# Storing the gate rows from ScalarE's queue instead of SyncE's in a hybrid encoder layer

### Which function is being tuned?

```python
def encoder_layer(x, mem, ...):
    h = rms_norm(x, g_mix)
    proj = h @ w_in
    qa, ka, va, qb, kb, vb, qm, gate_logits = jnp.split(proj, split_at, axis=-1)
...
    oa, _ = banded_attention(...)                # branch A
    ob = dilated_attention(qb, kb, vb, ...)      # branch B
    om = memory_attention(qm, mk, mv)            # branch M
    branches = jnp.stack([oa, ob, om], axis=2).astype(x.dtype)         # (N, S, 3, 512)
    y_br = jnp.einsum('nsbc,bcd->nsbd', branches, w_branch)            # (N, S, 3, 1024)
    gates = jax.nn.sigmoid(gate_logits.reshape(n, s, 3, 1024) + b_gate)
    x = x + jnp.sum(gates * y_br, axis=2) @ w_out
    h2 = rms_norm(x, g_mlp)
    return x + jnp.square(jax.nn.relu(h2 @ w_up)) @ w_down
```

### What does the change do?

The store of gate k is issued from ScalarE's queue, ahead of the tanh of gate k+2 and behind the wait for VectorE's result k that is already there. The last two are issued behind the last tanh, after a wait for the last result. SyncE keeps the loads and the other stores.

```diff
+        def act_store_gate(k):
+            kk, c, t = G_ORDER[k]
+            ac.dma_start(out=GT[4 * kk + c][:, t * TT:(t + 1) * TT], in_=gob[k % NGO][:]).then_inc(s_go[k % NGO], 16)
+
         def act_gate(k):
             kk, c, t = G_ORDER[k]
             j = 4 * kk + c
             ac.wait_ge(s_g, k + 1)
             if k >= 2:
                 ac.wait_ge(s_sig, k - 1)
+                act_store_gate(k - 2)
             ac.activation(out=tgb[k % 2][:], in_=bank[k % 2][:, :], func=AF.Tanh, scale=0.5,
                           bias=par[:, P_HALFB + j:P_HALFB + j + 1]).then_inc(s_tanh, 1)
 
-        def sp_gate(k):
-            kk, c, t = G_ORDER[k]
-            sy.wait_ge(s_sig, k + 1)
-            sy.dma_start(out=GT[4 * kk + c][:, t * TT:(t + 1) * TT], in_=gob[k % NGO][:]).then_inc(s_go[k % NGO], 16)
-
...
                     for _ in range(fillG[i]):
                         act_gate(kf)
                         kf += 1
+                        if kf == 192:
+                            ac.wait_ge(s_sig, 192)
+                            act_store_gate(190)
+                            act_store_gate(191)
...
-            kf, ks = 0, 0
             for i in range(STEPS):
                 for si in load_at.get(i, ()):
                     sp_load_tile(si)
...
-                if i < NI + LAG:
-                    for _ in range(fillG[i]):
-                        kf += 1
-                        while ks < kf - 2:
-                            sp_gate(ks)
-                            ks += 1
-            while ks < 192:
-                sp_gate(ks)
-                ks += 1
```

### What does the profiler show before the change?

The page is one execution under the profiler, slowest core; times in us unless marked ns, Lnnn a source line. Parts: engine busy times, 40 slices in busy tenths (PEclk is TensorE's granted clock), DMA queues, the critical chain, the costliest instruction groups (busy, mean ns, idle before and its releaser), DMA issues.

```text
span 2948.9 us, 44569 instructions; the slowest of 8 cores (2923.2 to 2948.9 us)
## 1 busy us (share of the span) xinstructions
PE 2564.5 (87%) x13515; PEld 1229.9 (42%) x13780; DVE 1384.7 (47%) x2213; ACT 1275.2 (43%) x2190; POOL 376.6 (13%) x303
## 2 busy tenths in 40 slices
PE   6889999995888879988894788876799999999998
PEld 3444333332444335544552344433244444444443
DVE  5666567774666335655564566642031231231221
ACT  5666666664777656576564122222020120120220
POOL 2111000000000001331233544430000000000000
PEclk9999999997999989999997899988899999999999
DMA  6446322224223367646774676649511011011010
GB/s 148 130 129 115 77 71 72 72 72 118 78 69 83 116 177 202 176 137 199 178 192 138 211 261 219 227 135 191 88 72 72 1 72 60 13 72 40 33 58 29
DMA packets 283331, 339.07 MB, mean 115 GB/s; under 512 B 34400, under 2 KB 244576, under 8 KB 280544
## 3 DMA queue, kind: packets, MB, share of 16 engines
q1 hardware_dynamic: 251344, 293.73, 31.3%
q0 software_dynamic: 31760, 42.47, 9.8%
HBM read 251.74 MB, written 126.88 MB: 128 GB/s over the span
## 4 chain that ended last, share of the span: by engine, by line
PE 73%; ACT 8%; issue 6%; DVE 5%; DMA 5%; another core or an unknown queue 1%; POOL 1%; SPq 0%; ACTq 0%; DVEq 0%; POOLq 0%
PE p_b L1479 15%; PE p_b L1467 15%; PE p_b L349 11%; PE p_b L994 9%; PE p_b L1317 6%; PE p_b L1330 4%; PE p_b L572 4%; PE p_b L363 2%; PE p_b L1090 2%; ACT t_E L681 1%; DMA t_wt<-w_in 1%; DVE t_cpb L447 1%; ACT t_lnb L402 1%; ACT t_lnb L405 1%
## 5 line engine op out<-in xcount | busy, mean ns | idle before, releaser
L349 PE MATMUL p_b<-t_hT,t_wt 128*128 128x512 bf16 x2063 | 493.8, 380 | 16.7 <-DVE t_hT L418 9.6
L1489 ACT ACTIVATE t_rl<-p_b 128x512 f32<-128x512 f32 x256 | 152.8, 597 | 753.7 <-PE p_b L1467 750.3
L1479 PE MATMUL p_b<-t_wdn,t_upT 128*128 128x512 bf16 x2007 | 447.6, 383 | 35.4 <-DMA t_wdn<-w_down 18.7
L1467 PE MATMUL p_b<-t_h2Tt,t_wup 128*128 128x512 bf16 x2007 | 443.0, 380 | 36.8 <-DMA t_h2Tt<-sH2T 31.2
L994 PE MATMUL p_b<-t_hT,t_wt 128*128 128x512 bf16 x1474 | 353.6, 384 | 21.6 <-ACT t_tgb L1004 11.9
L1501 DVE TENSOR_TENSOR t_upT<-t_rl 128x512 bf16<-128x512 f32 x256 | 177.2, 692 | 306.9 <-ACT t_rl L1489 306.9
L1479 PEld LDWEIGHTS p_b<-t_wdn,t_upT 128*128 128x128 bf16 x2048 | 200.9, 98 | 282.1 <-issue 46.0
L1467 PEld LDWEIGHTS p_b<-t_h2Tt,t_wup 128*128 128x128 bf16 x2048 | 200.6, 98 | 277.8 <-issue 37.7
L349 PEld LDWEIGHTS p_b<-t_hT,t_wt 128*128 128x128 bf16 x2112 | 197.3, 98 | 256.6 <-issue 44.3
L1509 DVE TENSOR_TENSOR t_x<-p_b,t_x 128x512 f32<-128x512 f32 x64 | 44.2, 691 | 432.8 <-PE p_b L1479 432.8
L994 PEld LDWEIGHTS p_b<-t_hT,t_wt 128*128 128x128 bf16 x1536 | 143.9, 99 | 165.2 <-issue 27.2
(11 more groups left out here) (128 smaller groups left out, 3074.2 us busy)
## 6 DMA issues: line engine op xcount, KB each, us to landing
y<-t_x SPq DMA_DIRECT2D x16, 2048.0 KB, 6.6
sGT<-t_gob SPq DMA_DIRECT2D x192, 128.0 KB, 5.2
t_gT<-sGT SPq DMA_DIRECT2D x8, 3072.0 KB, 17.7
t_wt<-w_in POOLq DMA_DIRECT2D x17, 1024.0 KB, 13.5
t_xt<-x SPq DMA_DIRECT2D x32, 512.0 KB, 7.5
t_x<-x SPq DMA_DIRECT2D x8, 2048.0 KB, 9.1
t_x<-y SPq DMA_DIRECT2D x8, 2048.0 KB, 7.7
sVB<-t_vst SPq DMA_DIRECT2D x24, 512.0 KB, 3.0
```

The lines of the kernel that those rows point to most:

```text
L349: i = te.matmul(a[:, :], lhsT=w[:, kc, u.col:u.col + 128], rhs=src[:, kc, :], start=(kc == 0), stop=(kc == 7))
L1467: ins = te.matmul(bank[u % 3][:, :], lhsT=wup[:, kc, c * 128:(c + 1) * 128], rhs=h2Tt[t % 2][:, kc, :], start=(kc == 0), stop=(kc == 7))
L1479: ins = te.matmul(bank[4 + half][:, :], lhsT=upT[:, c, s * 128:(s + 1) * 128], rhs=wdn[:, c, half * 512:(half + 1) * 512], start=(c == 0), ...
L1489: ac.activation(out=rl[u % 2][:], in_=bank[u % 3][:, :], func=AF.Relu).then_inc(s_rl, 1)
```

### What were the times without the change?

| quantity | us |
|---|---|
| measured time, three runs: median (lowest to highest) | 3240.69 (2954.66 to 3247.04) |
| profiled execution, its own time | 2949.91 |
| span of its slowest core, which the rows show | 2948.9 |
| spans of the eight cores | 2923.2 to 2948.9 |
| TensorE busy | 2564.5 (87%) |
| VectorE busy | 1384.7 (47%) |
| ScalarE busy | 1275.2 (43%) |
| GpSimd busy | 376.6 (13%) |
| gate store, from issue to landing, median | 5.2 |

### Did it help?

The edit hardly moved the run time (+0.31%).

Over 7 runs each, the changed kernel's median is 2962.16 us against 2954.66 us; the ratio is 1.0031 with a 95% interval of 1.0016 to 1.0046, that is 9.2 us (4.7 to 13.6) of 2954.66. Some executions of either kernel, with a die at a lower clock, lie 200 us and more above these; the ratios, and the means over executions further down, leave them out. The profiled execution took 2959.9 us; the slowest core's span is 2958.8 us (2948.9 before), and the mean of the eight spans rose from 2937.2 to 2950.5 us.

The account below looks back on a forecast made before the run. TensorE was taken to set the pace in the 1080 to 1610 us stage, busy 463.16 of 530 us. Terms of +7 - 4, about +3 us, against the lowest measured 2954.66 us gave 2958 us, range 2944 to 2985 us.

Parts of the forecast that it names:

- An issue costs ScalarE as much as SyncE, 64 us in all: In branch B's stage, 192 store issues at SyncE's median 333 ns add 64 us to ScalarE, 393 of 530 us.
- The strongest rival: An issue blocks ScalarE about 1 us or longer, filling the stage; kernel near 3020 us, over 2% slower; chance 0.10.
- In the steady stretches this hides: In branch B's stage, ScalarE's 2.05 us per gate fits the 2.76 us period; TensorE waits only for the tanh two gates back.
- The waits for the tanh grow by a fifth, 2 us: TensorE's 11.9 us of waits for ScalarE's tanh in branch B's stage grow in proportion to ScalarE's work per gate, some 2 us.
- Each closing burst of Ln and Exp loses 0.5 us, 4 us in all: Each of eight closing bursts on ScalarE has one or two issues more, about 0.5 us each, 4 us in all.
- The ring of six buffers holds, 1 us: Stores leave 5.5 us later and land after 5.3 us; VectorE needs the buffer after 16.5 us; rare late landings cost 1 us.
- rare late landing (up to 25.2 us): The exception to the ring of six holding: a store landing taking up to 25.2 us, counted as 1 us.
- SyncE's loads gain up to 4 us: No longer behind sigmoid waits, loads gain at most 2.0 us of TensorE's key waits and some 2 us ahead of the merge.

### Why was the prediction right on the size of the issue and wrong that it hides?

**Outcome.** I forecast 2958 us, 3 us more than before, too little to be told from no change, in a range of 2944 to 2985 us. Measured were 2962.16 us against 2954.66 us, a ratio of 1.0031 with an interval of 1.0016 to 1.0046, so 9.2 us (4.7 to 13.6). The time lies in the range and within 2%, but the loss is three times the forecast one and clear of what the measurement is uncertain by.

**The main cause.** The store's issue stands between the end of a gate's matmuls and its tanh, and in the tiles of dilation 16 that tanh is on TensorE's path: behind it VectorE scales and shifts, copies the numerators of branch B into their buffer Nacc, and TensorE's next matmuls wait for the bank that this copy frees. TensorE's waits for these copies grew from 11.9 to 18.9 us, and branch B, from its first to its last exp, from 506.7 to 520.2 us (means of the cores). With the same stores issued ahead of the wait for the gate's matmuls these waits were 9.8 us and branch B took 511.5 us; with the issue behind the tanh it took 511.1 us. So about 9 of the 13.5 us are the place of the issue, and 5.7 of these lie in the dilation-16 tiles, where the chain was read; for the other 3 the path was not followed. With the stores left on SyncE's queue and only a small transfer (16 rows of 1 KB) issued from that place branch B took 515.9 us, 9.2 us more than before (7.5 us by the mean span of several executions). With each store issued in two halves, 1.01 us of issue instead of 0.33, it took 539.3 us.

**An issue costs ScalarE as much as SyncE, 64 us in all.** Right: 326 ns at the median, 192 times, 63 us. The strongest rival, an issue that blocks ScalarE for 1 us and more, did not come; the longest on the slowest core took 502 ns, on any core 987 ns. When I forced 1 us by the halves, the kernel was 1.1% slower, not the 2% and more that the rival gave.

**"In the steady stretches this hides."** This is the step that failed. The prediction compared ScalarE's work, 2.05 us a gate, with a period of 2.76 us and let the issues of the steady stretches vanish in the rest, at nothing in its sum, as if the queue had the whole period to choose from. It has not: the issue was put behind the wait for the gate's last matmul, where ScalarE was idle, and delays everything in line behind it by its full length: 2.7 us in the first eight tiles of dilation 16, 0.34 us each, for an issue of 0.33 us. The prediction followed the tanh only to TensorE's gate two further on, not to VectorE's copies behind it. Of the 176 steps of branch B (one exp each), those of dilation 4 kept the rule: from step 24 to 56 the changed kernel lost 0.7 us. In the 16 tiles of dilation 16 it lost 6.6 us (2.7 and 3.9), and only 0.9 us with the issue moved ahead of the wait. Not all of the 3.9 us is the chain: 1.9 us of it fall on steps 93 to 96, where VectorE waits for the first half's output to land, and 1.5 us of these stay with the issue ahead. The sign was in the profile before: TensorE waited 11.2 us in 13 places for the copies into Nacc, 8.6 us of it in one place and the others about 0.2 us each, and I left that row out. Those 0.2 us say that the copies were on its path already, with nothing to spare; in the changed kernel they are near 0.57 us, and the row is 18.0 us.

**The waits for the tanh grow by a fifth, 2 us.** Right, as far as it went: on average of the cores they grew from 10.9 to 12.8 us, and were 11.0 us with the issue moved ahead of the wait. Set against each other, the two slowest cores (11.9 and 12.0 us) hide it, as they are not the same core. But it was the smaller row: the waits for the Nacc copies, left out, grew by 7.0 us.

**Each closing burst of Ln and Exp loses 0.5 us, 4 us in all.** Not borne out in this form. In the last stretch with such bursts, from step 116 to the end, the changed kernel lost 2.9 us, the kernel with the issue ahead 2.2 us, and the one with only the small extra transfer in the same place 0.6 us. TensorE's waits for the exp did grow there, from 1.7 to 4.5 us, but to 3.9 us with the issue ahead and to only 2.3 us with the small transfer. So the place of the issue explains little of it.

**The ring of six buffers holds, 1 us.** Right, and better than that: VectorE waited 2.3 us for landings before and 0.3 us after, on average of the cores. The "rare late landing (up to 25.2 us)" was a misreading: that figure is a 3 MB load of the merge, which the same line counts; the longest store of that core took 11.4 us. The six buffers hold, although the stores leave later, because the stores have a queue of their own. With SyncE's stores two gates later and nothing on ScalarE's queue, VectorE waited 34.0 us for buffers on the slowest core and the kernel was 1.0033 times the one before (1.0006 to 1.0060). The Trainium skill, "DMA: Bandwidth & Descriptors", section "Issuing engines are not separate DMA queues", says that transfers started by several engines share the same 16 DMA engines and that only the time to start them is saved. The traces agree on what is moved, 174 and 173 GB/s in the stage before and after; they add that an in-order queue also carries its waits, and that what is saved by leaving it is the stall behind them.

**SyncE's loads gain up to 4 us.** Nearly: TensorE's waits for keys fell from 2.4 to 0.5 us (means of the cores), and the way from branch B's last exp to the merge's first matmul from 39.4 to 38.4 us, 2.9 us together.

**Why 13.5 us became 9.** The metric is the slowest core. The mean span rose by 13.3 us (2937.2 to 2950.5), the slowest by 9.9 us (2948.9 to 2958.8). Branch B took 502.4 to 509.7 us on the cores before and 518.8 to 521.8 us after, so the cores that had been quickest lost most. Over several executions the two are closer: the mean span rose by 8.9 to 11.7 us, the time of the slowest core by 9.2.

**What stays open.** With the issue moved off the chain branch B is still 4.4 to 4.8 us longer than before (about 3 us by the mean span). It comes in three places: near step 94, where VectorE waits for the first half's output to land (3.3 us before, 4.4 us with the issue ahead, 4.7 us in the changed kernel, means of the cores); at step 116, where TensorE waits for gate weights and the granted clock falls behind the wait; and in the closing bursts. The clock is a part of it: with the issue ahead TensorE is busy 3.2 us longer than before in the same steps, in the changed kernel 4.0 us, and the granted clock in steps 112 to 118 is 0.853 and 0.852, against 0.930 before. One profile of each kernel stands behind these, and the length of step 116 differs between the cores of one kernel by up to 7.8 us. The small transfer alone did not bring the loss in the bursts back, which points to the moved stores; that was not tested.

### What carries over to other kernels?

An issue on a compute engine's queue cost its 0.3 us on TensorE's path or close to nothing, depending on which side of a wait it stood. Put it ahead of the wait for the data that the engine is about to work on, or behind that work, never between them; whether the engine has idle time on average says nothing on this. Before calling an engine's delay hidden, follow its result through the other engines' program order to the waits of the one that sets the pace; a wait of 0.2 us there is a path without slack. Compare rows of two kernels as means over the cores, not slowest core against slowest core.

### What did the runs show of the hardware that I had not expected?

**Half a store was slower to issue than a whole one.** 128 rows took 326 ns from ScalarE's queue, 64 rows 506 ns (medians of 494 to 601 on the eight cores), 16 rows 308 ns. The halves came in pairs, back to back, so it may be the pair and not the size; no run tells that.

**Tiny rows held up the others.** 190 transfers of 128 rows of 4 bytes, 0.11 MB, took branch B from 506.7 to 969.1 us in an execution of 3520.64 us (the quickest took 3406.18), and the landing of GpSimd's 1 MB weight loads in it from 11.3 and 12.6 to 42.9 and 41.5 us. 16 rows of 1 KB in the same place left these at 11.8 and 12.4 us, and the gate stores at 5.1 us. The Trainium skill, "DMA: Bandwidth & Descriptors", section "Specifications", gives 512 B as the least for full rate and names a read-modify-write below it. The queue's rows agree that these rows are far from full rate: 0.11 MB in 1.6% of the engines' time, against 293.73 MB in 43.0% on SyncE's queue. The read-modify-write itself no run here shows. That such transfers make the loads of another queue land three to four times later is what the runs add.

**A wait of 3.4 us can cost the clock or not.** In both kernels TensorE waits at step 116 for gate weights, on core 0 for 3.35 and 3.38 us. Just ahead of it a gate's eight matmuls ran at a granted clock of 1.00 in both; in the wait itself it was 1.00 (1414.9 to 1418.4 us) and 0.87 (1420.4 to 1423.7 us). The windows view of the 7 us that begin with the end of the wait (window; its length; busy us and instructions of TensorE, its weight loads, VectorE, ScalarE and GpSimd; granted clock, DMA share, GB/s), before:

```profile
1418.00:1425.00 7.00, 6.54 (x43) 3.67 (x44) 3.45 (x7) 2.92 (x5) 1.55 (x1) 1.00 0.42 145
```

and after:

```profile
1423.00:1430.00 7.00, 6.22 (x22) 2.93 (x23) 1.28 (x2) 1.66 (x3) 0.75 (x1) 0.52 0.17 57
```

The granted clock is 1.00 (2.4 GHz) in the one and 0.52, almost wholly the lower level of 1.2 GHz, in the other, and TensorE gets through 43 and 22 matmuls in 7 us. From the end of the wait to the end of the second gate behind it 4.28 us passed before (1418.46 to 1422.74) and 7.16 us after (1423.78 to 1430.94), 2.9 us more. Why the clock fell in the one and not in the other is not shown.
